# Multiplying the output gate's projection inside the second gated attention, in lumps between its score products

## The chip, the cores and the metric

The kernel runs on one core of one Trainium2 chip. The metric is the device time of one execution in microseconds (us); less is better. Before the change the median of three runs is 3658.01 us (3656.84 to 3659.85).

The core's engines take their instructions each from a queue of its own, in order, and wait for one another through semaphores: TensorE (PE; PEld is its weight load), VectorE (DVE), ScalarE (ACT), GpSimd (POOL) and SyncE (SP), which here only starts transfers.

## The reference, cut to what matters

The kernel computes two transformer blocks on 512 tokens of width 1024. The change lies in the second block, in its first branch, a gated linear attention with 8 heads of 128:

```python
h = rmsnorm(x, norm_mix_w[l])
proj = h @ w_in[l]
hq, hf, hi, hg, ... = split_cols(proj, IN_SIZES_2)
o_hg = hgrn2_mix(hq, hf, hi, lbs[l])
o_hg = (head_rms(o_hg).reshape(B, S, 1024) * hg_norm_w[l]
        * jax.nn.silu(hg))
```

`hq` and `hf` make the queries, the forget gates and the keys, `hi` the values. `hg`, the output gate, is used only at the end: its silu multiplies the heads' outputs. So the product that makes `hg`, 1024 by 1024 on 512 tokens, may stand anywhere ahead of that.

## The kernel before, in words

**Projections.** Activations lie transposed, 128 features to a partition tile, 512 tokens along the row. A projection (`linear_block`, line 594) makes one output tile of 128 features at a time. Its 128x1024 piece of weights is loaded by SP into one of two ring slots (512 KB); ACT rounds it to a high half (line 708), POOL subtracts to get the low half (line 754), and PE multiplies 24 times into one bank of PSUM: eight pairs "high weight with high and low input" and then eight "low weight with high input" (`low_last`, lines 562 to 570). DVE evicts the tile and scales it by the tokens' root (`c.r`, line 864). `mix2` (line 3229) lets the first projection, `w_hg`, make 24 tiles: 8 of queries, 8 of forget logits, 8 of the output gate. Then `linear_tokens` (line 909) makes the values; beside it ACT runs sigmoids for the forget gates and the 8 silus of the output gate (`silu_steps`, line 1438), and DVE the forget gates and keys.

**The attention.** `forget_attention` (line 1457) then runs in a block of its own. It works on two heads at a time, `a` and `a+1`, for a = 0, 2, 4, 6, and in each through seven levels that double the reach inside a chunk of 128 tokens. At a level, for each head: PE makes score products (`scores`, line 1528; four 128x128 products, each written as two instructions, at levels 0 to 4, line 1539; smaller ones at levels 5 and 6, line 1545). DVE takes what the level's mask allows out of PSUM (`masked`, line 1681), then multiplies decay into half of k and of q (line 1662) and grows the decay products (line 1664). PE's next level for that head waits for the DVE's multiplications (`moved`), and DVE's mask copy and multiplications wait for PE's products. The order on DVE is: copy and decay of head a, copy and decay of head a+1, next level.

**What is threaded in.** After the last level PE makes the diagonal products of the next pair (`diagonal`, line 1525) in banks 2, 6 and 4 in turn. While pair a runs its levels, PE also finishes pair a-2: transposes (`turn`, line 1553), chunk states (line 1563), outputs (lines 1573 and 1575), sums of squares (line 1582). ACT copies the transposes (line 1616), squares and copies the outputs (lines 1622, 1623), and takes the root of each head's sum of squares (`head_root`: a logarithm at line 1627 and an exponential at line 1629, into the spent tile of k). DVE sums the states (lines 1694, 1697). POOL multiplies each head's output by its gate (line 1723). At the start of the block SP loads the first two pieces of the next projection, ACT and POOL split the first (lines 1631, 1719). The block ends when every engine is done; the next projection follows.

The loop on PE that sets the order:

```python
for a in range(0, H, 2):
    for l in range(LV):
        scores(a, l)
        scores(a + 1, l)
        if l == LV - 1 and a + 2 < H:
            diagonal(a + 2)
            diagonal(a + 3)
        ...
```

Of the kernel before, what the change touches and what calls it, by code (L numbers as in the profile page):

```python
# [1022 lines left out]

class Convolution:
# [432 lines left out]
def forget_attention(c, q, k, F, v, out, gate, masks, masks_loaded, then):  # L1457
# [13 lines left out]
    BASE = (2, 6, 4)  # L1471
    with ExitStack() as ctx:
# [11 lines left out]
        summed, o_squared, o_free, o_summed, o_log, o_rstd, gated = (  # L1484
            tally("summed"), tally("o_squared"), tally("o_free"), tally("o_summed"), tally("o_log"), tally("o_rstd"),
# [25 lines left out]

        with nc.Block() as block:
            @block.sync
            def _(sp):
                for s, piece in enumerate(then):
                    sp.dma_start(c.ring[:, s * SLOT:s * SLOT + D], piece
                                 ).then_inc((c.slot0_loaded, c.slot1_loaded)[s].sem, 16)

            @block.tensor
            def _(pe):  # L1520
                def diagonal(h):
                    if h >= 3:
                        pe.wait_ge(base_kept.sem, base_kept.at(h - 2))
                    for j in range(NCH):
                        mm = pe.matmul(cut(c.ps[:, BASE[h % 3], :], j), cut(k(h), j), cut(q(h), j), start=True, stop=True)
                    mm.then_inc(diag_done.sem, 1)

                def scores(h, l):
                    w = 2 ** l
                    if l == 0:  # L1530
                        pe.wait_ge(q_made.sem, q_made.at(h + 1))
                    else:
                        pe.wait_ge(moved.sem, moved.at(move(h, l)))
                    if l < MASKED:
                        n = level(h, l) - 1
                        if n >= 2:
                            pe.wait_ge(kept.sem, kept.at(n - 1))
                        for j in range(NCH):
                            mm = pe.matmul(cut(c.ps[:, n % 2, :], j), cut(k(h), j), cut(q(h), j), start=True, stop=True)
                        mm.then_inc(level_done.sem, 1)  # L1540
                        return
                    for b in range(T // (2 * w)):
                        left, right = slice(2 * w * b, 2 * w * b + w), slice(2 * w * b + w, 2 * w * (b + 1))
                        rows = slice(2 * w * b % P, 2 * w * b % P + w)
                        mm = pe.matmul(c.ps[rows, BASE[h % 3], right], k(h)[:, left], q(h)[:, right], start=True, stop=True)
                    mm.then_inc(region_done.sem, 1)

                def turn(h):
                    pe.wait_ge(moved.sem, moved.at(move(h, LV)))
                    if h:  # L1550
                        pe.wait_ge(turn_kept.sem, turn_kept.at(h))
                    for j in range(CARRY):
                        mm = pe.transpose(cut(c.ps[:, 3, :], j), cut(k(h), j), c.ident)
                    mm.then_inc(turned.sem, 1)

                def states(h):
                    pe.wait_ge(turn_kept.sem, turn_kept.at(h + 1))
                    if h >= 2:
                        pe.wait_ge(o_log.sem, o_log.at(h // 2 * 2))
# [18 lines left out]
                def sum_squares(h):  # L1578
                    if h:
                        pe.wait_ge(o_log.sem, o_log.at(h))  # L1580
                    pe.wait_ge(o_squared.sem, o_squared.at(h + 1))
                    pe.matmul(c.ps[:, 7, :], c.ones, sq[:, h % 2, :], start=True, stop=True).then_inc(o_summed.sem, 1)
                diagonal(0)
# [27 lines left out]
            def _(act):  # L1611
                def keep_turn(h):
# [3 lines left out]
                    act.copy(kendT[:, h % 2, :], c.ps[:, 3, 0:CARRY * P]).then_inc(turn_kept.sem, 1)  # L1616
# [8 lines left out]
                def head_root(h):  # L1625
                    act.wait_ge(o_summed.sem, o_summed.at(h + 1))
                    act.activation(k(h), c.ps[:, 7, :], ACT.Ln, bias=c.eps[:], scale=1.0 / P).then_inc(o_log.sem, 1)
                    act.wait_ge(o_log.sem, o_log.at(h + 1))
                    act.activation(k(h), k(h), ACT.Exp, scale=-0.5).then_inc(o_rstd.sem, 1)
                act.wait_ge(c.slot0_loaded.sem, c.slot0_loaded.at(16))  # L1630
                act.copy(c.w_hi[:, 0:D], c.ring[:, 0:D]).then_inc(c.hi_done.sem, 1)
                for a in range(0, H, 2):
# [4 lines left out]
                    head_root(a)  # L1637
                    head_root(a + 1)
# [3 lines left out]
            def _(dve):  # L1642
                def decay(h, l):
# [32 lines left out]
                def keep_base(h):  # L1676
                    dve.wait_ge(region_done.sem, region_done.at(region(h, LV - 1)))
                    masked(h, MASKED, BASE[h % 3]).then_inc(base_kept.sem, 1)
# [36 lines left out]
            def _(pool):  # L1715
                pool.memset(A[:], 0.0).then_inc(zeroed.sem, 1)
                pool.sem_inc(c.lo_done.sem, 2)
                pool.wait_ge(c.hi_done.sem, c.hi_done.at(1))
                pool.tensor_tensor(c.w_lo[:, 0:D], c.ring[:, 0:D], c.w_hi[:, 0:D].bitcast(F32), ALU.subtract
                                   ).then_inc(c.lo_done.sem, 1)  # L1720
                for h in range(H):
                    pool.wait_ge(o_free.sem, o_free.at(h + 1))
                    pool.tensor_tensor(out(h), out(h), gate(h), ALU.mult).then_inc(gated.sem, 1)
                pool.wait_ge(gated.sem, gated.at(H))
    c.spend(1, zeroed)
    c.spend(H, diag_done, q_made, base_kept, turned, turn_kept, summed, o_squared, o_free, o_summed, o_log, o_rstd, gated)
# [6 lines left out]
    c.started = (2, 1)  # L1733
# [1495 lines left out]
def mix2(c, x_in, block, joint):  # L3229
# [3 lines left out]
    with ExitStack() as outer:  # L3233
# [3 lines left out]
        with ExitStack() as ctx:  # L3237
# [4 lines left out]
            linear(c, d["w_hg"], DT, 24, hh, hl, proj, then=first_pieces_tokens(d["w_hg_v"]), takes=x_in,  # L3242
                   loads=[(masks[:], d["level_masks"], masks_loaded)], run=block, head=False, tail=False, tokens_next=True)
            with ExitStack() as inner:
                F = c.sb(inner, "forget", [P, 8, T])
                with ExitStack() as gates:
# [4 lines left out]
                                  beside=(lambda dve: (vector(dve), scale(dve)), steps + silu_steps(c, g, 8) + [log_and_exp]),  # L3251
                                  run=block, head=False)
                joint.close()
                for t, n in ((c.a_ready, 2), (c.b_ready, 1), (c.act_done, 8), (c.dve_done, 8), (c.d_ready, 8),
                             (c.g_ready, 8), (c.h_ready, 1)):
                    t.close(n)
                forget_attention(c, lambda h: q[:, h, :], lambda h: f[:, h, :], lambda h: F[:, h, :], lambda j: v[:, j, :],
                                 lambda h: q[:, h, :], lambda h: g[:, h, :], masks, masks_loaded,
                                 first_pieces(d["w_branch_hg"]))
# [842 lines left out]
def layout(i):  # L4102
# [28 lines left out]
    out["w_hg"] = tiles_of(np.concatenate([w[:, 0:2048], w[:, 3072:4096]], axis=1))  # L4131
# [60 lines left out]
```

## Time and profile before

| | us |
|---|---|
| median of three runs | 3658.01 |
| lowest, highest | 3656.84, 3659.85 |
| span of the profiled execution | 3653.7 |
| PE busy, share of the span | 3534.0 (97%) |
| DVE busy, share of the span | 2019.5 (55%) |
| POOL busy, share of the span | 1657.0 (45%) |

The span runs from the first to the last instruction of one profiled execution; of that execution no other time was taken. The three timed runs lie 3.1 to 6.2 us above its span, the median 4.3 us. "Busy" counts an instruction from its start to its end; PE's instructions are pipelined, so that a busy PE can still take more. In the rows of the timeline a run of like instructions is merged: start, length of the whole run, engine, line, what it writes and reads, count, and in brackets the idle time ahead of it and what ended that.

### The profile page before, as it was taken

To read this page: it belongs to the slowest core of one execution; us is meant where nothing else is said; L and a number is where in the kernel's file an instruction comes from. 1 tells how busy PE (TensorE), PEld (TensorE's weight loads), DVE (VectorE), ACT (ScalarE), POOL (GpSimd) and SP (SyncE) were. 2 spreads that over 40 slices of the span, in tenths; PEclk is the share of its full clock that TensorE was granted. 3 is DMA by queue.
4 is the path that set the end of the run, shared out by engine and by line. 5 is a ranking of instruction groups with operands and counts; after the bars stand their busy time and mean duration, and the time that the engine had idled before them with its cause. 6 is when DMAs were issued, how large, how long until landed. Compare 5 with 4: busy or idle time off the path is not lost. (4 is left out here: it accounts for less than half of the span.)

```text
span 3653.7 us, 49938 instructions
## 1 busy us (share of the span) xinstructions
PE 3534.0 (97%) x17289; PEld 2972.2 (81%) x17289; DVE 2019.5 (55%) x3587; ACT 1391.4 (38%) x2163; POOL 1657.0 (45%) x828
## 2 busy tenths in 40 slices
PE   8899899999999999998899999999999999999999
PEld 6678688886678888887687778779999999888887
DVE  7825344403654440128416151468899992788887
ACT  3333332224653222231211342333349994333333
POOL 5344364444106444441343344536786776344321
PEclk9999999999999999999999999999999999999999
DMA  5133133232003322330132123234779997999997
GB/s 177 36 93 94 35 110 98 89 96 99 20 24 109 97 90 95 96 92 12 55 112 81 52 87 95 90 125 149 260 234 318 381 379 291 366 361 361 362 361 268
DMA packets 275170, 580.21 MB, mean 159 GB/s; under 512 B 119713, under 2 KB 153889, under 8 KB 273617
## 3 DMA queue, kind: packets, MB, share of 16 engines
q1 hardware_dynamic: 238160, 444.07, 37.2%
q0 software_dynamic: 36864, 134.23, 10.3%
q8 instruction: 88, 1.44, 0.2%
q14 instruction: 58, 0.47, 0.0%
HBM read 523.66 MB, written 54.56 MB: 158 GB/s over the span
## 5 line engine op out<-in xcount | busy, mean ns | idle before, releaser
L754 POOL TENSOR_TENSOR w_lo<-ring,w_hi 128x1024 fp32r<-128x1024 f32 (+1 forms) x176 | 455.2, 2587 | 637.7 <-ACT w_hi L708 637.7
L566 PE MATMUL ps<-h_hi,w_hi 128*128 128x512 f32 x1512 | 591.3, 391 | 2.5 <-DVE proj_ssd L864 1.3
L567 PE MATMUL ps<-h_lo,w_hi 128*128 128x512 f32 x1512 | 589.5, 390 | 0.0
L708 ACT CAST w_hi<-ring 128x1024 fp32r<-128x1024 f32 (+1 forms) x176 | 194.8, 1107 | 670.8 <-PE ps L570 639.8
L3712 POOL TENSOR_TENSOR w_lo<-ring,w_hi 128x1024 fp32r<-128x1024 f32 x142 | 358.8, 2531 | 149.1 <-ACT w_hi L3573 148.0
L3573 ACT CAST w_hi<-ring 128x1024 fp32r<-128x1024 f32 x270 | 283.0, 1048 | 315.2 <-PE ps L559 185.7
L3763 PE MATMUL ps<-h_hi,w_hi 128*128 128x384 f32 (+1 forms) x1152 | 399.2, 347 | 2.8 <-DVE h_lo L482 2.6
L3764 PE MATMUL ps<-h_lo,w_hi 128*128 128x384 f32 (+1 forms) x1152 | 394.1, 342 | 0.0
L570 PE MATMUL ps<-h_hi,w_lo 128*128 128x512 f32 x1512 | 373.4, 389 | 0.0
L566 PEld LDWEIGHTS ps<-h_hi,w_hi 128*128 128x128 f32 x1512 | 284.5, 188 | 63.7 <-issue 4.7
L3716 POOL DMA_INDIRECT xT<-in_expert_v,row_index x128 | 183.8, 1436 | 329.3 <-DVE ps L4011 316.4
L567 PEld LDWEIGHTS ps<-h_lo,w_hi 128*128 128x128 f32 x1512 | 284.6, 188 | 59.3 <-issue 0.5
L570 PEld LDWEIGHTS ps<-h_hi,w_lo 128*128 128x128 f32 x1512 | 283.9, 188 | 58.8
L2250 POOL TENSOR_TENSOR w_lo<-ring,w_hi 128x1024 fp32r<-128x1024 f32 x84 | 209.5, 2494 | 220.0 <-ACT w_hi L2219 220.0
L557 PE MATMUL ps<-w_hi,one_hots 128*128 128x512 f32 x768 | 299.4, 390 | 0.9 <-DVE one_hots L3997 0.9
L559 PE MATMUL ps<-w_hi,one_hots 128*128 128x512 f32 x768 | 299.0, 389 | 0.0
L558 PE MATMUL ps<-w_lo,one_hots 128*128 128x512 f32 x768 | 299.0, 389 | 0.0
L3767 PE MATMUL ps<-h_hi,w_lo 128*128 128x384 f32 (+1 forms) x1152 | 230.0, 341 | 1.8 <-POOL w_lo L3712 1.8
L3763 PEld LDWEIGHTS ps<-h_hi,w_hi 128*128 128x128 f32 x1152 | 217.2, 189 | 11.3 <-DVE h_lo L482 3.9
L862 DVE TENSOR_TENSOR xT<-xT,ps 128x512 f32<-128x512 f32 (+1 forms) x48 | 33.0, 688 | 347.5 <-PE ps L570 341.1
L3764 PEld LDWEIGHTS ps<-h_lo,w_hi 128*128 128x128 f32 x1152 | 217.5, 189 | 4.5
L3767 PEld LDWEIGHTS ps<-h_hi,w_lo 128*128 128x128 f32 x1152 | 203.3, 188 | 7.5 <-POOL w_lo L3712 2.4
(477 smaller groups left out, 7187.1 us busy)
## 6 DMA issues: line engine op xcount, KB each, us to landing
ring<-in_expert_u SPq DMA_DIRECT2D x128, 512.0 KB, 5.0
ring<-in_expert_v SPq DMA_DIRECT2D x128, 512.0 KB, 10.2
ring<-in_w_gate_up SPq DMA_DIRECT2D x88, 512.0 KB, 3.6
acts<-expert_gelu SPq DMA_DIRECT2D x128, 192.0 KB
gates<-peer_region SPq DMA_DIRECT2D x48, 512.0 KB, 8.4
peer_region<-acts SPq DMA_DIRECT2D x128, 192.0 KB, 7.6
peer_region<-gates SPq DMA_DIRECT2D x128, 192.0 KB, 8.7
ring<-in_w_down SPq DMA_DIRECT2D x32, 704.0 KB, 4.1
```

Of the source, the lines that this page charges most:

```text
L557: pe.matmul(out, w_hi, x_hi, start=start, stop=False)
L558: pe.matmul(out, w_hi, x_lo, start=False, stop=False)
L559: return pe.matmul(out, w_lo, x_hi, start=False, stop=stop)
L566: pe.matmul(out, w_hi[:, at], x_hi(k), start=start and k == 0, stop=False)
L567: pe.matmul(out, w_hi[:, at], x_lo(k), start=False, stop=False)
L570: mm = pe.matmul(out, w_lo[:, k * P:(k + 1) * P], x_hi(k), start=False, stop=stop and k == n - 1)
L754: pool.tensor_tensor(half(c.w_lo, s), raw(s), half(c.w_hi, s).bitcast(F32), ALU.subtract).then_inc(c.lo_done.sem, 1)
L3573: act.copy(at_slot(c.w_hi, i), at_slot(c.ring, i)).then_inc(c.hi_done.sem, 1)
L3712: pool.tensor_tensor(at_slot(c.w_lo, i), at_slot(c.ring, i), at_slot(c.w_hi, i).bitcast(F32), ALU.subtract).then_inc(c.lo_done.sem, 1)
L3763: pe.matmul(to, c.w_hi[:, at[k]], hh(k)[:, x0:T], start=k == 0, stop=False)
L3764: pe.matmul(to, c.w_hi[:, at[k]], hl(k)[:, x0:T], start=False, stop=False)
L3767: mm = pe.matmul(to, c.w_lo[:, at[k]], hh(k)[:, x0:T], start=False, stop=k == DT - 1)
```

## The change

The output gate's 8 tiles leave the projection `w_hg`, which keeps 16. They are made inside `forget_attention` by a new class, `Beside`: SP loads the 8 pieces (and after them the next projection's two), ACT rounds (`high`), POOL subtracts (`low`), PE multiplies, ACT copies the tile out of PSUM (`keep`, banks 3 and 4), POOL multiplies it by `c.r` (`scale`), ACT takes the silu. Twelve parts make a tile, each two matmuls; a table `FILL` says how many parts follow each score product. It has 16 entries of six parts, here called lumps: 12 matmuls, half a tile each.

Besides: the diagonals of a pair's second head lose the third bank (`BASE`), so that they wait for the last mask copy of the head two before, and stand after the sums of squares; the transposes move to bank 5; the silus leave the values' stage; the roots of heads 0 to 5 are put off: ACT only copies the sums (`keep_sum`), and takes one logarithm and one exponential over six heads (128x3072), after a switch of its function table, behind the sums of head 5 and ahead of the copies of the transposes of heads 6 and 7.

```diff
+class Beside:
+    PARTS = 12
...
+    def sync(self, sp):
+        c, nb = self.c, self.nb
+        for m in range(nb):
+            sp.wait_ge(c.lo_done.sem, c.lo_done.at(1 + m))
+            sp.dma_start(self.slot(c.ring, m), self.w[m, :, :]).then_inc(self.loaded[m % 2].sem, 16)
...
+    def products(self, pe, parts):
+        for n in range(self.part, self.part + parts):
+            m, k = n // self.PARTS, n % self.PARTS
...
+            if k == 0:
+                pe.wait_ge(c.hi_done.sem, c.hi_done.at(1 + m))
+                pe.wait_ge(c.bank_free.sem, c.bank_free.at(1 + m))
+            if k < DT:
+                w = self.slot(c.w_hi, m)[:, k * P:(k + 1) * P]
+                pe.matmul(out, w, self.hi(k), start=k == 0, stop=False)
+                pe.matmul(out, w, self.lo(k), start=False, stop=False)
+                continue
...
+    def keep(self, act, m):
+        act.wait_ge(c.piece_free.sem, c.piece_free.at(3 + m))
+        act.copy(self.dst(m), c.ps[:, self.banks[m % 2], :]).then_inc(c.bank_free.sem, 1)
+        if m + 2 < self.nb:
+            self.high(act, m + 2)
+    def scale(self, pool, m):
+        pool.wait_ge(c.bank_free.sem, c.bank_free.at(3 + m))
+        pool.tensor_tensor(self.dst(m), self.dst(m), c.r[:], ALU.mult).then_inc(self.scaled.sem, 1)
+        if m + 2 < self.nb:
+            self.low(pool, m + 2)
 def forget_attention(...)
-    BASE = (2, 6, 4)
+    BASE = (2, 6)
+        FILL = ((6, 0, 6, 0, 0, 6, 0, 0, 6, 0, 6, 0, 6, 0), (6, 0, 0, 0, 6, 0, 0, 6, 0, 0, 0, 6, 0, 0),
+                (6, 0, 0, 0, 6, 0, 0, 6, 0, 0, 0, 6, 0, 0), (6, 0, 0, 0, 6, 0, 0, 0, 0, 0, 0, 0, 0, 0))
                 for a in range(0, H, 2):
                     for l in range(LV):
                         scores(a, l)
+                        fill.products(pe, FILL[a // 2][2 * l])
                         scores(a + 1, l)
-                        if l == LV - 1 and a + 2 < H:
-                            diagonal(a + 2)
-                            diagonal(a + 3)
+                        fill.products(pe, FILL[a // 2][2 * l + 1])
...
+                    if a + 2 < H:
+                        diagonal(a + 2)
+                        diagonal(a + 3)
 (ACT)
+                act.preload_act_table(ACT.Silu)
+                fill.high(act, 0)
+                fill.high(act, 1)
+                fill.keep(act, 0)
+                fill.keep(act, 1)
+                fill.silu(act, 0)
...
+                for a in range(0, H - 2, 2):
                     keep_turn(a)
                     keep_turn(a + 1)
+                    fill.keep(act, 3 + a)
+                    fill.silu(act, 2 + a)
                     outputs(a)
                     outputs(a + 1)
...
+                    keep_sum(a)
+                    keep_sum(a + 1)
...
+                act.preload_act_table_set(LOG_AND_EXP)
+                head_root(0, H - 2)
+                keep_turn(H - 2)
+                keep_turn(H - 1)
+                fill.high(act, fill.nb)
...
 (mix2)
-            linear(c, d["w_hg"], DT, 24, hh, hl, proj, ...
+            linear(c, d["w_hg"], DT, 16, hh, hl, proj, ...
```

## Rows read from the trace of the kernel before

**Rows 1.** Busy by stretch: start:end length, PE PEld DVE ACT POOL, PEclk, DMA share, GB/s.

```profile
1480.00:1610.60 130.60, 130.60 (x578) 107.81 (x577) 17.01 (x26) 27.87 (x29) 59.93 (x26) 1.00 0.33 96
1610.60:1658.50 47.90, 45.99 (x199) 36.95 (x198) 22.17 (x33) 19.91 (x27) 18.00 (x8) 1.00 0.21 65
1658.50:1757.00 98.50, 82.98 (x729) 71.48 (x729) 93.09 (x242) 18.63 (x32) 12.16 (x8) 0.98 0.04 12
```

**Rows 2.** Timeline, DVE's evictions of `w_hg`'s tiles 21 and 24.

```profile
1594.65 0.69 DVE L864 TENSOR_TENSOR proj_hg<-ps,root 128x512 f32 x1 [4.73 <-PE ps L570]
...
1610.98 0.69 DVE L864 TENSOR_TENSOR proj_hg<-ps,root 128x512 f32 x1 [4.76 <-PE ps L570]
```

**Rows 3.** Groups by line, DVE, 1658.5 to 1757: mask copies and idle before.

```profile
L1681 DVE COPY_PREDICATED scores<-level_masks,ps 128x512 f32<-128x512 int32 x48 | 34.8, 726 | 2.8 <-PE ps L1539 2.7
```

**Rows 4.** Timeline, 1672 to 1676: a stretch of one level, both heads.

```profile
1672.89 1.16 PE L1539 MATMUL ps<-proj_hg 128*128 128x128 f32 x8 [0.34 <-DVE proj_hg L1662]
...
1674.29 0.71 DVE L1681 COPY_PREDICATED scores<-level_masks,ps 128x512 f32<-128x512 int32 x1
1674.31 0.97 PEld L1539 LDWEIGHTS ps<-proj_hg 128*128 128x128 f32 x8 [0.45 <-DVE proj_hg L1662]
...
1675.67 0.72 DVE L1681 COPY_PREDICATED scores<-level_masks,ps 128x512 f32<-128x512 int32 x1
```

**Rows 5.** Timeline, DVE's states between two mask copies.

```profile
1690.93 0.28 DVE L1697 COPY S<-ps 128x128 f32<-128x128 f32 x1
...
1691.89 0.72 DVE L1681 COPY_PREDICATED scores<-level_masks,ps 128x512 f32<-128x512 int32 x1
```

**Rows 6.** Timeline, the start of the attention.

```profile
1658.49 0.80 SPq L1516 DMA_DIRECT2D ring<-in_w_branch_hg  x2
...
1660.45 2.05 PE L1539 MATMUL ps<-proj_hg 128*128 128x128 f32 x16
...
1662.12 1.04 ACT L1631 CAST w_hi<-ring 128x1024 fp32r<-128x1024 f32 x1 [16.60 <-DMA ring<-in_w_branch_hg]
```

**Rows 7.** Timeline, POOL's two-operand instructions and DVE's beside them.

```profile
1662.28 0.74 DVE L1662 TENSOR_TENSOR proj_hg<-proj_hg,forget 128x256 f32<-128x256 f32 x2
...
1663.24 2.35 POOL L1719 TENSOR_TENSOR w_lo<-ring,w_hi 128x1024 fp32r<-128x1024 f32 x1 [2.94 <-ACT w_hi L1631]
1663.28 0.73 DVE L1681 COPY_PREDICATED scores<-level_masks,ps 128x512 f32<-128x512 int32 x1
1663.91 2.30 DVE L1662 TENSOR_TENSOR proj_hg<-proj_hg,forget 128x256 f32<-128x256 f32 x2
...
1747.57 1.27 POOL L1723 TENSOR_TENSOR proj_hg<-proj_hg 128x512 f32<-128x512 f32 x1 [19.31 <-ACT proj_hg L1623]
1748.03 1.43 DVE L1662 TENSOR_TENSOR proj_hg<-proj_hg,gate_products 128x256 f32<-128x256 f32 x2
```

**Rows 8.** Timeline, the second head's last mask copy and the next pair's first multiplications.

```profile
1682.12 0.71 DVE L1681 COPY_PREDICATED scores<-level_masks,ps 128x512 f32<-128x512 int32 x1
1682.74 1.27 DVE L1646 TENSOR_TENSOR proj_hg<-proj_hg,forget 128x512 f32<-128x512 f32 x2
```

**Rows 9.** Timeline, ACT: its table load, and the roots, output and transposes at the end.

```profile
1614.82 1.28 ACT L2938 ACT_TABLE_LOAD   x1
...
1750.67 0.58 ACT L1623 COPY proj_hg<-ps 128x512 f32<-128x512 f32 x1
...
1755.26 0.69 ACT L1627 ACTIVATE proj_hg<-ps,eps 128x512 f32<-128x512 f32 x1 [1.48 <-PE ps L1582]
...
1755.98 0.63 ACT L1629 ACTIVATE proj_hg<-proj_hg 128x512 f32<-128x512 f32 x1
1756.52 0.46 ACT L1616 COPY kendT<-ps 128x384 f32<-128x384 f32 x1
1757.12 0.52 PE L1553 MATMUL ps<-basic,proj_hg 128*128 128x128 f32 x3 [1.57 <-ACT kendT L1616]
```

**Rows 10.** Busy by stretch, columns as in Rows 1: where the clock fell.

```profile
1668.50:1680.00 11.50, 9.16 (x86) 7.91 (x86) 11.00 (x34) 0.00 (x0) 0.00 (x0) 0.86 0.01 1
```

More of the change, by code:

```diff
@@ L1454, in scaled, with forget_attention @@
     return program
-def forget_attention(c, q, k, F, v, out, gate, masks, masks_loaded, then):
+def forget_attention(c, q, k, F, v, out, roots, gate, masks, masks_loaded, fill):
     nc = c.nc
     H, LV, MASKED = 8, 7, 5
-    BASE = (2, 6, 4)
+    BASE = (2, 6)
     with ExitStack() as ctx:
@@ L1514, in _ @@
             def _(sp):
-                for s, piece in enumerate(then):
-                    sp.dma_start(c.ring[:, s * SLOT:s * SLOT + D], piece
-                                 ).then_inc((c.slot0_loaded, c.slot1_loaded)[s].sem, 16)
+                fill.sync(sp)
             @block.tensor
@@ L1544, in scores @@
                         rows = slice(2 * w * b % P, 2 * w * b % P + w)
-                        mm = pe.matmul(c.ps[rows, BASE[h % 3], right], k(h)[:, left], q(h)[:, right], start=True, stop=True)
+                        mm = pe.matmul(c.ps[rows, BASE[h % 2], right], k(h)[:, left], q(h)[:, right], start=True, stop=True)
                     mm.then_inc(region_done.sem, 1)
@@ L1615, in keep_turn @@
                         act.wait_ge(s_summed.sem, s_summed.at(h - 1))
[L1616 removed]
+                    act.copy(kendT[:, h % 2, :], c.ps[:, 5, 0:CARRY * P]).then_inc(turn_kept.sem, 1)
                 def outputs(h):
@@ L1631, in _, with head_root @@
-                act.copy(c.w_hi[:, 0:D], c.ring[:, 0:D]).then_inc(c.hi_done.sem, 1)
-                for a in range(0, H, 2):
+                    act.copy(k(h), c.ps[:, 7, :]).then_inc(sum_kept.sem, 1)
+                def head_root(h, n=1):
+                    act.wait_ge(sum_kept.sem, sum_kept.at(h + n))
+                    act.activation(roots(h, n), roots(h, n), ACT.Ln, bias=c.eps[:], scale=1.0 / P).then_inc(o_log.sem, n)
+                    act.wait_ge(o_log.sem, o_log.at(h + n))
+                    act.activation(roots(h, n), roots(h, n), ACT.Exp, scale=-0.5).then_inc(o_rstd.sem, n)
@@ L1639, in _ @@
+                keep_turn(H - 1)
+                fill.high(act, fill.nb)
+                outputs(H - 2)
+                outputs(H - 1)
+                keep_sum(H - 2)
+                head_root(H - 2)
+                keep_sum(H - 1)
+                head_root(H - 1)
                 act.wait_ge(o_rstd.sem, o_rstd.at(H))
@@ L1732, in forget_attention @@
     c.spend(CARRY * H, s_made)
-    c.started = (2, 1)
+    fill.close()
 class Decayed:
@@ L3241, in mix2 @@
             masks_loaded = c.tally("masks_loaded")
-            linear(c, d["w_hg"], DT, 24, hh, hl, proj, then=first_pieces_tokens(d["w_hg_v"]), takes=x_in,
+            linear(c, d["w_hg"], DT, 16, hh, hl, proj, then=first_pieces_tokens(d["w_hg_v"]), takes=x_in,
                    loads=[(masks[:], d["level_masks"], masks_loaded)], run=block, head=False, tail=False, tokens_next=True)
@@ L4130, in layout @@
     w = i["w_in_2"][0]
-    out["w_hg"] = tiles_of(np.concatenate([w[:, 0:2048], w[:, 3072:4096]], axis=1))
+    out["w_hg"] = tiles_of(w[:, 0:2048])
+    out["w_hg_g"] = tiles_of(w[:, 3072:4096])
     out["w_hg_v"] = wide_tiles_of(w[:, 2048:3072])
```

122 lines of the change are left out of this document (93 added, 29 removed).

## The prediction, made before the changed kernel ran

> **What bounds the kernel now.** I read the busy times by stretch first, then the timeline of the stretches that the change touches. In the stretch of `w_hg` and in that of the values PE is busy for 130.60 of 130.60 and 45.99 of 47.90 us [rows 1]: whatever PE doesn't multiply there is saved in full, and nothing that other engines shed there is worth anything. In the attention it is the other way round: DVE is busy 93.09 of 98.50 us, PE 82.98 (and its weight load, which is nearer to what PE must issue, 71.48) [rows 1]. DVE's 48 mask copies waited for PE's score products for only 2.7 us in all [rows 3], while each group of score products waits for DVE [rows 4]. So the change moves work from a stretch where PE is the bound into one where DVE is, with PE right behind it.
>
> What the reader is to see in [rows 4] is how tight that is. One head's level takes DVE 1.38 us (from the mask copy at 1674.29 to that at 1675.67). PE issues a group of scores in 0.97, so it has 0.45 us to spare before the next. A group that starts at 1672.89 is ready at 1674.05 and is taken at 1674.29: 0.24 us of slack.
>
> **The sum, part by part.**
>
> *Removed.* From the eviction of tile 21 to that of tile 24 pass 1610.98 - 1594.65 = 16.33 us, so 5.44 a tile [rows 2]. Eight tiles leave a stretch in which PE is never idle: -43.5 us. The 8 evictions, casts and subtractions that leave with them lay beside PE and are worth nothing; nor are the 8 silus taken from ACT in the values' stage, where PE is the bound too. (There the sigmoids now come two to a piece, not three; DVE's 22.17 us of work in 47.90 cover that.)
>
> *Lumps.* A lump is half a tile: 2.72 us of PE, 16 of them. PE is in order, so one behind `scores(a, l)` holds back `scores(a+1, l)`, and with it DVE, which is at that head's copy by then. Off go PE's spare 0.45 and the slack 0.24 [rows 4]: 2.03 us a lump, 32.5 in all. Three lumps (level 2 of a = 2, 4, 6) stand where DVE has states to add, 1691.89 - 1690.93 = 0.96 us that need nothing of PE's next scores [rows 5]: -2.9, so **+29.6**. No row shows such a lump. Bounds: 22.4, if a lump takes the spare time of both heads' scores (2.72 - 0.90 - 0.24, and the states), and 43.5, if nothing covers it. I stay with the value from the order of the queues.
>
> *First lump.* Its weights are loaded in the block: the transfer starts at 1658.49, ACT's cast begins at 1662.12 and takes 1.04 [rows 6]. PE could start the lump at about 1661.4 (half of the 2.05 us of both heads' scores behind 1660.45) and gets weights at 1663.2: **+1.8** (0 to 3.6). Later pieces are asked for a whole tile ahead and cost nothing: the DMA share there is 0.04 [rows 1].
>
> *POOL beside DVE.* Eight subtractions and eight scalings come to POOL within the block. [Rows 7] show what that does: the subtraction runs from 1663.24 to 1665.59; DVE's mask copy beside it takes its usual 0.73, but the two multiplications that follow take 2.30 instead of 0.74 and end just behind POOL. So POOL's two-operand instruction holds DVE's. It cost 1.56 of its 2.35 us; a 1.27 us multiplication by POOL cost 1.43 - 0.74 = 0.69. POOL starts on a tile as soon as ACT has copied it, 0.58 us behind the lump's end [rows 9], which is when DVE gets its scores back. Subtractions 0 and 1 fall into the wait for the first lump; 6 are left: 6 x 1.56 + 8 x 0.69 = 14.9, less the 1.56 that the block has now: **+13.3**. Bounds: -1.6, if all fall into waits of DVE, and 6 x 2.35 + 8 x 1.27 - 1.6 = 22.7, if each holds it throughout. The two rows are of the same instructions in the same block, so I take their value.
>
> The Trainium skill ("SBUF — State Buffer", Who interferes with whom) says that a VectorE instruction with two SBUF inputs and a GpSimd one that reads SBUF exclude each other, and the later one waits for all of the other. By the page alone the term would be the upper bound and the time 9.4 us more; the mask copy, with one SBUF input, passes in the row as the page has it.
>
> *Diagonals.* The second head's diagonals must now wait for the mask copy of the head two before, which ends at 1682.83; with 1.16 us for such a group [rows 4] they are ready at 1683.99. DVE's second multiplication of the pair starts at about 1683.4 now, half way through the 1.27 us [rows 8]. 0.6 us, three times: **+1.8** (0 to 3.5).
>
> *End of the block.* Now ACT goes from the sum of head 5 (1755.26) to the first transposes' copy (1756.52) in 1.26 us [rows 9], and PE's next transposes wait for that copy. In its place come a copy of 0.58, a table load of 1.28 [rows 9], and a logarithm and an exponential on 3072 columns. 512 columns take 0.63 [rows 9] and 1024 take 1.04 [rows 6], 0.41 per 512 more: 2.7 us each. That makes 7.2 us, 6.0 more, and nothing hides it: PE has only transposes, states and outputs of the last pair left, which need that copy, and so has DVE. The last two sums are also copied first: 0.6. **+6.6** (5.5 to 8). The two extra pieces' cast on ACT lies in its wait for the outputs. The silus' own table load at the start lies in ACT's wait for the first piece [rows 6].
>
> *Clock.* PE's clock now falls once in this block, behind the hold of [rows 7], when PE had little to do: 0.86 over 11.5 us, or 3.2 us at 1.2 instead of 2.4 GHz [rows 10], worth 1.6 us where PE is waited for. With longer waits of PE for a held DVE I take one more: **+1.6** (-1.6 to 8).
>
> Sum: -43.5 + 29.6 + 1.8 + 13.3 + 1.8 + 6.6 + 1.6 = +11.2 us. On the profiled execution's span, 3653.7, that is 3664.9; the median of the runs lies 4.3 above the span, and I add the difference to the median: 3658.0 + 11.2 = **3669.2**.
>
> **Rivals.** 0.2% is 7.3 us, about what a measurement of this kernel can tell from no change.
>
> 1. *POOL's instructions fall into DVE's waits.* DVE waits 2 us at each lump anyway. If POOL's two instructions per tile mostly lie there, their term is -1.6 instead of 13.3 and the sum -3.7: 3654.3, no change. For it: 16 waits. Against it: POOL's turn comes behind the tile's end, not in the lump.
>
> 2. *PE becomes the bound, and the lumps fill its gaps (faster).* DVE's lag is caught up while PE works, so that lumps, holds, late weights and diagonals all share PE's idle time. That is 98.50 - 82.98 = 15.5 us by its matmuls, or 27.0 by its weight loads [rows 1]. The block would grow by 43.5 less that, 16.5 to 28.0, and the end's 6.6: between 20.4 and 8.9 faster, in the middle 3643. It decides where a lump with all that comes beside it costs less than (43.5 - 6.6 - 7.3) / 16 = 1.85 us. Against it: DVE is busy 94% of the block and has nothing else to do during a lump, so what it loses isn't caught up.
>
> 3. *The clock falls at most tiles.* If each of six holds by a subtraction lets PE's clock fall as in [rows 10], the lump behind it runs at half speed for 3.2 us: six times 1.6 instead of once, 8.0 more: 3677.
>
> **How the numbers follow.** The forecast has 0.56, rival 1 0.20, rival 2 0.12, rival 3 0.12. Faster by over 0.2% is rival 2: 0.12. Within 0.2% are rival 1 and 0.02 of the forecast's lower edge: 0.22. Slower is the rest: 0.66. The forecast's own range is 3660 to 3679, mostly POOL's term between 5 and 20. The range reaches down over rival 1 to the slow end of rival 2 (3649) and up over rival 3 with a lump term some 6 us higher: 3650 to 3683. Most of rival 2, and the case in which nothing covers the lumps, are left out.
>
> **What would show it.** Right: the stretch of `w_hg` is 43 to 44 us shorter; the attention's block takes some 55 us more; DVE's mask copies wait for PE about 2 us behind each lump, 20 to 30 in all; multiplications at line 1662's place last up to 2.7 us behind each subtraction by POOL; the copy of head 6's transposes stands 7 us behind the sum of head 5. Wrong: a block that grows by under 40 us (lumps or holds hidden), PE's weight load over 85% busy there (rival 2), or the granted clock under 0.95 in it (rival 3).

## The result, and the profile after

| us | before | after |
|---|---|---|
| median of the runs (4 and 4, same chip) | 3658.93 | 3674.32 |
| lowest, highest | 3656.84, 3661.48 | 3671.51, 3676.50 |
| span of the profiled execution | 3653.7 | 3669.7 |
| DVE busy | 2019.5 | 2035.5 |
| POOL busy | 1657.0 | 1671.1 |

The ratio is 1.0044 (1.0032 to 1.0056): 15.4 us slower, more than the 0.2% that can be told from no change. The forecast had the sign (0.66 for slower) and its range holds the time; its point, 3669.2, is 5 us low. The spans differ by 16.0, about as the medians do, so the two traces can be set against each other.

The table of stretches of the kernel after (columns as in [rows 1]): the rest of `w_hg`, the values, the attention up to its last mask copy, and its end.

```profile
1480.00:1567.00 87.00, 87.00 (x386) 71.67 (x384) 11.32 (x18) 19.27 (x21) 40.79 (x18) 1.00 0.32 97
1567.00:1614.60 47.60, 45.93 (x199) 36.93 (x197) 23.34 (x33) 13.06 (x18) 18.90 (x7) 1.00 0.21 64
1614.60:1764.00 149.40, 128.02 (x921) 109.23 (x921) 111.03 (x242) 31.03 (x50) 40.73 (x23) 0.95 0.11 36
1764.00:1786.30 22.30, 9.77 (x47) 7.72 (x47) 1.98 (x6) 14.06 (x16) 4.88 (x3) 0.77 0.00 1
```

Against [rows 1], the stretch of `w_hg` is shorter and PE never idles in what is left of it. The values take as long as before, with fewer silus on ACT. In the attention nobody is full any more: DVE is busy 111 of 149 us, PE 128, its weight load 73%. Before, DVE was busy 94% of it. So the block has become a chain in which PE and DVE wait for each other.

The marks that bound the block, from the timelines of both kernels: the last eviction of `w_hg` in the kernel after (before: 1610.98, [rows 2]), and DVE's first work on the next projection's input, once in the kernel before and once after.

```profile
1567.32 0.69 DVE L864 TENSOR_TENSOR proj_hg<-ps,root 128x512 f32 x1 [4.77 <-PE ps L570]
...
1786.85 1.41 DVE L477 SCALAR_TENSOR_TENSOR whole<-proj_hg,cols_sb 128x512 f32<-128x512 f32 x2 [9.57 <-PEq L1604]
```

```profile
1769.98 1.41 DVE L477 SCALAR_TENSOR_TENSOR whole<-proj_hg,cols_sb 128x512 f32<-128x512 f32 x2 [8.29 <-PEq L1512]
```

43.7 us are gained at the first mark, and at the second the kernel is 16.9 us late: the block and its end grew by 60.5. What follows the second mark takes 1882.8 to 1889.3 us from one profiled execution to the next in every kernel of this study, though its code is the same in all. Where a few us matter below, this second mark is the sharper measure; it is called **the end mark**. It is read from one execution of each kernel, and what lies ahead of the attention shifts it too: DVE's first work on the first pair starts between 1615.6 and 1617.9 in the changed kernels, whose code is the same up to there. So the length of **the loop**, from that start to the end of the last mask copy, is given beside it where it decides: 96.5 us before, 148.0 after. What lies between the loop and the mark is called **the end**: 13.7 us before, 22.9 after.

Where the 60 us are, by groups of instructions of DVE from 1605 to 1770: what of the loop's work the change slows. The kernel before (its mask copies are [rows 3]):

```profile
L1662 DVE TENSOR_TENSOR proj_hg<-proj_hg,gate_products 128x256 f32<-128x256 f32 x96 | 37.8, 433 | 0.0
...
L1664 DVE TENSOR_TENSOR gate_products<-gate_products 128x128 f32<-128x128 f32 (+4 forms) x40 | 11.3, 282 | 0.0
...
L1662 DVE TENSOR_TENSOR proj_hg<-proj_hg,forget 128x256 f32<-128x256 f32 x16 | 7.5, 511 | 0.0
...
L1646 DVE TENSOR_TENSOR proj_hg<-proj_hg,forget 128x512 f32<-128x512 f32 x8 | 5.2, 677 | 1.9 <-PE ps L1525 1.9
```

The kernel after:

```profile
L1786 DVE TENSOR_TENSOR proj_hg<-proj_hg,gate_products 128x256 f32<-128x256 f32 x96 | 52.6, 590 | 6.8 <-PE ps L1635 6.8
L1805 DVE COPY_PREDICATED scores<-level_masks,ps 128x512 f32<-128x512 int32 x48 | 35.3, 736 | 27.9 <-PE ps L1629 27.9
L1788 DVE TENSOR_TENSOR gate_products<-gate_products 128x128 f32<-128x128 f32 (+4 forms) x40 | 10.4, 260 | 0.0
L1770 DVE TENSOR_TENSOR proj_hg<-proj_hg,forget 128x512 f32<-128x512 f32 x8 | 9.4, 1200 | 3.7 <-PE ps L1615 3.7
L1786 DVE TENSOR_TENSOR proj_hg<-proj_hg,forget 128x256 f32<-128x256 f32 x16 | 6.2, 430 | 0.0
```

Two columns answer two steps of the sum. The last column is DVE's waits for PE: 27.9 + 6.8 + 3.7 = 38.4 against 2.8 + 1.9 = 4.7 before, **+33.7**. The busy column is what POOL's reads do to DVE's multiplications: 52.6 + 10.4 + 9.4 + 6.2 = 78.6 against 61.8, **+16.8**, while the 48 mask copies beside them are unchanged (35.3 against 34.8). The rest, some 9 us, is the end of the block.

One lump and one hold, from the timeline of the kernel after:

```profile
1618.11 1.04 ACT L1059 CAST w_hi<-ring 128x1024 fp32r<-128x1024 f32 x1 [2.23 <-DMA ring<-in_w_hg_g]
...
1622.08 1.95 PE L1629 MATMUL ps<-proj_hg 128*128 128x128 f32 x16
1623.17 0.75 DVE L1805 COPY_PREDICATED scores<-level_masks,ps 128x512 f32<-128x512 int32 x1 [3.58 <-PE ps L1629]
...
1627.46 1.27 POOL L1104 TENSOR_TENSOR proj_hg<-proj_hg,root 128x512 f32<-128x512 f32 x1 [3.28 <-ACT proj_hg L1097]
...
1628.33 3.17 DVE L1786 TENSOR_TENSOR proj_hg<-proj_hg,gate_products 128x256 f32<-128x256 f32 x2
1628.69 2.52 POOL L1064 TENSOR_TENSOR w_lo<-ring,w_hi 128x1024 fp32r<-128x1024 f32 x1
...
1631.55 2.07 PE L1629 MATMUL ps<-proj_hg 128*128 128x128 f32 x8 [3.01 <-DVE proj_hg L1786]
...
1633.28 0.77 PE L1083 MATMUL ps<-h_hi,w_hi 128*128 128x512 f32 x1
```

The first lump waits for its weights (cast until 1619.15) and DVE for the scores behind it, 3.58 us. When the tile is done, POOL scales it (1627.46) and at once subtracts the next low half (1628.69). DVE's two multiplications, 0.74 together when alone, take 3.17: the first gets through when the scaling ends, the second waits for all of the subtraction. PE, which needs both, has nothing to do for 3.0 us. Its granted clock falls to the lower of its two levels (1.2 instead of 2.4 GHz), so that the next lump starts with a matmul of 0.77 us, where the first lump's took 0.50. The granted clock by stretch, at the three longest falls of the kernel after:

```profile
1630.00:1638.00 8.00, 6.45 (x20) 5.48 (x21) 4.62 (x10) 0.00 (x0) 1.21 (x1) 0.57 0.21 68
1657.50:1665.00 7.50, 5.76 (x22) 5.34 (x23) 4.65 (x9) 0.00 (x0) 0.69 (x1) 0.54 0.23 70
1767.00:1777.50 10.50, 5.16 (x24) 4.93 (x25) 1.98 (x6) 5.26 (x5) 2.34 (x1) 0.51 0.00 1
```

The third lies in the end of the block, whose timeline in the kernel after is this (before: [rows 9]):

```profile
1762.95 0.58 ACT L1721 COPY proj_hg<-ps 128x512 f32<-128x512 f32 x1 [2.25 <-PE ps L1673]
1763.56 1.28 ACT L1750 ACT_TABLE_LOAD   x1
1764.85 2.85 ACT L1725 ACTIVATE proj_hg<-proj_hg,eps 128x3072 f32<-128x3072 f32 x1
1767.80 2.76 ACT L1727 ACTIVATE proj_hg<-proj_hg 128x3072 f32<-128x3072 f32 x1
1770.47 0.46 ACT L1710 COPY kendT<-ps 128x384 f32<-128x384 f32 x1
...
1771.03 0.87 PE L1644 MATMUL ps<-basic,proj_hg 128*128 128x128 f32 x3 [7.78 <-issue]
```

From the sum of head 5 to the first transposes' copy 7.5 us pass, 1.26 before; PE waits 7.8 us for that copy and then works at half speed. ACT's first square of the last pair's outputs, before and after:

```profile
1762.12 0.60 ACT L1622 ACTIVATE sq<-ps 128x512 f32<-128x512 f32 x1 [3.97 <-PE ps L1575]
```

```profile
1778.36 0.60 ACT L1716 ACTIVATE sq<-ps 128x512 f32<-128x512 f32 x1 [5.00 <-PE ps L1666]
```

From the transposes' copy to that square the same work takes 5.6 us before (from 1756.52, [rows 9]) and 7.9 after (from 1770.47).

### The profile page after: what moved, and what is told of

Read it like the earlier page. It is cut to its first block and busy times, and to the rows that moved or that the text cites. A ratio compares the mean times of both kernels' runs of the same rounds, so it can differ in the third digit from the quotient of the medians.

```text
span 3669.7 us, 49894 instructions
## 1 busy us (share of the span) xinstructions
PE 3541.6 (97%) x17289; PEld 2979.0 (81%) x17289; DVE 2035.5 (55%) x3579; ACT 1398.3 (38%) x2169; POOL 1671.1 (46%) x836
## 3 DMA queue, kind: packets, MB, share of 16 engines
q0 software_dynamic: 36864, 134.23, 10.2%
## 5 line engine op out<-in xcount | busy, mean ns | idle before, releaser
L754 POOL TENSOR_TENSOR w_lo<-ring,w_hi 128x1024 fp32r<-128x1024 f32 (+1 forms) x168 | 435.2, 2591 | 613.4 <-ACT w_hi L708 613.4
L566 PE MATMUL ps<-h_hi,w_hi 128*128 128x512 f32 x1448 | 566.8, 391 | 2.5 <-DVE proj_ssd L864 1.3
L567 PE MATMUL ps<-h_lo,w_hi 128*128 128x512 f32 x1448 | 564.7, 390 | 0.0
L708 ACT CAST w_hi<-ring 128x1024 fp32r<-128x1024 f32 (+1 forms) x168 | 186.3, 1110 | 635.7 <-PE ps L570 600.6
L570 PE MATMUL ps<-h_hi,w_lo 128*128 128x512 f32 x1448 | 357.6, 389 | 0.0
L566 PEld LDWEIGHTS ps<-h_hi,w_hi 128*128 128x128 f32 x1448 | 272.6, 188 | 61.0 <-issue 4.7
L567 PEld LDWEIGHTS ps<-h_lo,w_hi 128*128 128x128 f32 x1448 | 272.5, 188 | 56.9 <-issue 0.5
L570 PEld LDWEIGHTS ps<-h_hi,w_lo 128*128 128x128 f32 x1448 | 271.9, 188 | 56.3
L3902 PEld LDWEIGHTS ps<-h_hi,w_hi 128*128 128x128 f32 x1152 | 217.3, 189 | 11.3 <-DVE h_lo L482 3.8
L3903 PEld LDWEIGHTS ps<-h_lo,w_hi 128*128 128x128 f32 x1152 | 217.6, 189 | 4.5
L3906 PEld LDWEIGHTS ps<-h_hi,w_lo 128*128 128x128 f32 x1152 | 203.2, 188 | 7.5 <-POOL w_lo L3851 2.4
## 6 DMA issues: line engine op xcount, KB each, us to landing
ring<-in_expert_v SPq DMA_DIRECT2D x128, 512.0 KB, 10.2
```

The costliest lines, as they stand in the source:

```text
L566: pe.matmul(out, w_hi[:, at], x_hi(k), start=start and k == 0, stop=False)
L567: pe.matmul(out, w_hi[:, at], x_lo(k), start=False, stop=False)
L570: mm = pe.matmul(out, w_lo[:, k * P:(k + 1) * P], x_hi(k), start=False, stop=stop and k == n - 1)
L754: pool.tensor_tensor(half(c.w_lo, s), raw(s), half(c.w_hi, s).bitcast(F32), ALU.subtract).then_inc(c.lo_done.sem, 1)
L3902: pe.matmul(to, c.w_hi[:, at[k]], hh(k)[:, x0:T], start=k == 0, stop=False)
L3903: pe.matmul(to, c.w_hi[:, at[k]], hl(k)[:, x0:T], start=False, stop=False)
```

## The experiments

Theory: what PE multiplies in a lump delays DVE by the lump's length less PE's spare time (some 30 us in all), POOL's subtractions hold DVE's multiplications (some 14), and ACT's roots hold back the last pair (6 to 9). The rivals of the prediction are tested with it. Each kernel ran beside the kernel before on the same chip; "after" in the end mark's column is 1786.85.

| kernel | median | ratio to before (95%) | end mark | against after |
|---|---|---|---|---|
| e1_spread | 3659.68 | 1.0003 (0.9993 to 1.0013) | 1768.54 | -18.3 |
| e2_two_matmuls | 3647.72 | 0.9974 (0.9965 to 0.9984) | 1760.35 | -26.5 |
| e3_memset | 3662.59 | 1.0011 (1.0002 to 1.0021) | 1772.59 | -14.3 |
| e4_turns_first | 3670.86 | 1.0035 (1.0022 to 1.0047) | 1779.93 | -6.9 |
| e5_spread_turns | 3656.86 | 0.9994 (0.9985 to 1.0003) | 1766.52 | -20.3 |
| e6_low_by_dve | 3654.04 | 0.9987 (0.9978 to 0.9996) | 1766.61 | -20.2 |
| e7_first_lump | 3652.27 | 0.9983 (0.9974 to 0.9992) | 1763.11 | -23.7 |
| e8_first_lump_dve | 3651.15 | 0.9982 (0.9973 to 0.9991) | 1763.16 | -23.7 |

By the medians, each set against the kernel before on its own chip (after: +15.4), the kernels gain 0.6 to 4.4 us less on after than by the mark: e1 13.9, e2 25.9, e3 11.0, e4 2.8, and e5 to e8 16.8, 19.6, 20.8 and 21.9.

### e1_spread: the same parts, in small pieces

```diff
-        FILL = ((6, 0, 6, 0, 0, 6, 0, 0, 6, 0, 6, 0, 6, 0), (6, 0, 0, 0, 6, 0, 0, 6, 0, 0, 0, 6, 0, 0),
-                (6, 0, 0, 0, 6, 0, 0, 6, 0, 0, 0, 6, 0, 0), (6, 0, 0, 0, 6, 0, 0, 0, 0, 0, 0, 0, 0, 0))
+        FILL = ((0, 0, 3, 3, 3, 3, 3, 3, 3, 3, 3, 3, 3, 3), (2, 1, 2, 1, 2, 1, 2, 1, 2, 2, 2, 2, 2, 2),
+                (2, 1, 2, 1, 2, 1, 2, 1, 2, 2, 2, 2, 2, 2), (2, 1, 2, 1, 2, 1, 2, 1, 0, 0, 0, 0, 0, 0))
```

> The same 96 parts, but one to three behind nearly every score product instead of sixteen lumps of six; nothing else changes. Theory (a lump costs because it is longer than the 0.69 us that a score product can be late): 12 places of three parts cost 1.36 - 0.69 = 0.67 us each, 20 places of two 0.22, the places of one nothing, 12 us in all instead of the 30 to 34 us for which DVE now waits. So some 18 us less than the changed kernel: about 3656. Rival (PE is the bound, its 43.5 us of added work cost the same wherever they stand): within 5 us of the changed kernel, 3670 to 3676.

Measured 3659.68, no change from before, and 3.7 us over the theory's time; the end mark comes 18.3 us earlier, as the theory has it. (The table has 24 places of two parts, not 20; by the same sum that is 13 us, not 12.) The same groups of DVE in this kernel:

```profile
L1786 DVE TENSOR_TENSOR proj_hg<-proj_hg,gate_products 128x256 f32<-128x256 f32 x96 | 45.0, 510 | 3.1 <-PE ps L1635 3.0
L1805 DVE COPY_PREDICATED scores<-level_masks,ps 128x512 f32<-128x512 int32 x48 | 35.1, 732 | 7.0 <-PE ps L1629 7.0
L1788 DVE TENSOR_TENSOR gate_products<-gate_products 128x128 f32<-128x128 f32 (+4 forms) x40 | 15.7, 393 | 0.0
L1786 DVE TENSOR_TENSOR proj_hg<-proj_hg,forget 128x256 f32<-128x256 f32 x16 | 11.2, 741 | 0.0
L1770 DVE TENSOR_TENSOR proj_hg<-proj_hg,forget 128x512 f32<-128x512 f32 x8 | 10.1, 1272 | 5.9 <-PE ps L1615 5.9
```

The waits fall from 38.4 to 16.0 us, the mask copies' alone from 27.9 to 7.0. POOL's holds stay (82.0 busy against 78.6). PE has just as many matmuls in the block, so it isn't the work but its size in one piece that DVE waited for: at one to three parts (0.45 to 1.36 us) PE's spare time in each head's level takes most of it, at six (2.72) it can't. That also rules out rival 2, by which PE's amount of work would set the length of the block: the amount is the same here.

Two other things differ in this run. The clock doesn't fall in its loop, as it does twice in after's; but e3 below keeps the lumps of six, has no fall in the loop either, and waits 36.8 us. And the first lump no longer waits for its weights; e7 puts it back, and its loop is no longer than that of e5, which has e1's table.

### e2_two_matmuls: lumps of next to no length

```diff
-                pe.matmul(out, w, self.hi(k), start=k == 0, stop=False)
-                pe.matmul(out, w, self.lo(k), start=False, stop=False)
+                if k == 0:
+                    pe.matmul(out, w, self.hi(k), start=True, stop=False)
...
-            for j in (2 * (k - DT), 2 * (k - DT) + 1):
+            for j in (DT - 1,) if k == self.PARTS - 1 else ():
```

> Leaves out all but three of each gate tile's 24 matmuls (the gate is wrong); loads, casts, subtractions, copies and waits stay. That takes 8 x 21 x 0.227 = 38 us from PE inside the attention. Theory (PE's lumps and POOL's holds add up on DVE): DVE's waits behind lumps go, 30 us, and POOL's holds stay about 16 us: 3644. Rival (the holds are the cause, and the waits behind lumps largely stand in the same time): under 15 us less, 3660 or more.

Measured 3647.72, the end mark 26.5 us earlier (the loop 27.7 shorter). The mask copies' wait is near that of before, and the holds stay: the four groups of multiplications are busy 78.2 us, 78.6 in after.

```profile
L1786 DVE TENSOR_TENSOR proj_hg<-proj_hg,gate_products 128x256 f32<-128x256 f32 x96 | 48.6, 546 | 0.8 <-PE ps L1635 0.8
L1805 DVE COPY_PREDICATED scores<-level_masks,ps 128x512 f32<-128x512 int32 x48 | 34.8, 726 | 5.2 <-PE ps L1629 5.1
L1788 DVE TENSOR_TENSOR gate_products<-gate_products 128x128 f32<-128x128 f32 (+4 forms) x40 | 13.5, 337 | 0.0
L1786 DVE TENSOR_TENSOR proj_hg<-proj_hg,forget 128x256 f32<-128x256 f32 x16 | 9.9, 661 | 0.0
L1770 DVE TENSOR_TENSOR proj_hg<-proj_hg,forget 128x512 f32<-128x512 f32 x8 | 6.2, 774 | 5.0 <-PE ps L1615 5.0
```

So the lumps, late first weights included, cost at least 26.5. PE has less to do here, and its clock fell for 10.2 us twice and 3.4 once in the block, so score products at full speed might show a little more; no run has that.

### e3_memset: POOL writes instead of subtracting

```diff
     def low(self, pool, m):
         c = self.c
         pool.wait_ge(c.hi_done.sem, c.hi_done.at(1 + m))
+        if m < self.nb:
+            pool.memset(self.slot(c.w_lo, m).bitcast(F32), 0.0).then_inc(c.lo_done.sem, 1)
+            return
```

> POOL writes zeros over the low halves of the gate's eight weight pieces instead of subtracting (leaves out the low half of the gate's weights): as many instructions in the same places, but they read nothing. Theory (a subtraction holds DVE because both read SBUF twice at once): DVE's multiplications beside it take their usual 0.4 us, six holds of 2.15 us go, and 11 to 13 us with them: 3662. Rival (the holds stand in the shade of PE's lumps): the waits for PE grow by as much, the time falls by under 4 us.

Measured 3662.59; the end mark 14.3 us earlier. Nearly the same waits as after (36.8 us in all, 38.4 in after), shorter multiplications (busy 65.5, 78.6 in after): 13.1 us of holds go, and they don't come back as waits.

```profile
L1789 DVE TENSOR_TENSOR proj_hg<-proj_hg,gate_products 128x256 f32<-128x256 f32 x96 | 40.7, 465 | 8.0 <-PE ps L1638 8.0
L1808 DVE COPY_PREDICATED scores<-level_masks,ps 128x512 f32<-128x512 int32 x48 | 35.3, 735 | 26.1 <-PE ps L1632 26.1
L1791 DVE TENSOR_TENSOR gate_products<-gate_products 128x128 f32<-128x128 f32 (+4 forms) x40 | 11.5, 287 | 0.0
L1773 DVE TENSOR_TENSOR proj_hg<-proj_hg,forget 128x512 f32<-128x512 f32 x8 | 7.3, 929 | 2.7 <-PE ps L1618 2.7
L1789 DVE TENSOR_TENSOR proj_hg<-proj_hg,forget 128x256 f32<-128x256 f32 x16 | 6.0, 416 | 0.0
```

The granted clock in the loop of e1 and in that of this kernel (columns as in [rows 1]):

```profile
1614.60:1745.00 130.40, 121.33 (x921) 103.05 (x921) 114.71 (x242) 30.56 (x50) 42.70 (x23) 1.00 0.14 41
```

```profile
1614.60:1749.00 134.40, 122.76 (x921) 104.61 (x921) 97.68 (x242) 30.79 (x50) 28.21 (x23) 1.00 0.13 40
```

Both are at full clock throughout; the waits are 16.0 us there and 36.8 here. So the clock isn't what the small pieces of e1 gained.

The same place as in the timeline of after, in this kernel:

```profile
1628.33 1.04 DVE L1789 TENSOR_TENSOR proj_hg<-proj_hg,gate_products 128x256 f32<-128x256 f32 x2
1628.68 0.96 POOL L1065 MEMSET w_lo<- 128x1024 f32 x1
```

The pair takes 1.04 instead of 3.17; the memset lies wholly beside DVE's instructions and holds none. So it is not POOL's being busy, nor its writing, that holds DVE; what the memset lacks is the subtraction's two operands to read. Rival 1, by which the subtractions lie in DVE's waits anyway, gave less than 4 us for this edit: it falls.

### e4_turns_first: the last transposes' copies ahead of the roots

```diff
-                act.preload_act_table_set(LOG_AND_EXP)
-                head_root(0, H - 2)
                 keep_turn(H - 2)
                 keep_turn(H - 1)
+                act.preload_act_table_set(LOG_AND_EXP)
+                head_root(0, H - 2)
```

> ACT copies the transposes of heads 6 and 7 before the table switch and the roots of heads 0 to 5 instead of behind them. Theory (the end of the block waits for that copy): the copy moves from 7.5 us behind head 5's sum to under 1, the roots fall into the wait for the last outputs and delay those by about 1 us, and PE's clock need not fall: 6 us less, 3668. Rival (the roots are in the way wherever they stand, since the last outputs' squares wait for them on ACT): under 2 us less.

Measured 3670.86: by the medians a gain of 2.8, between the theory's 6 and the rival's 2. Of the 6.9 us at the end mark 3.9 are the end's (from the last mask copy's end to the mark 19.0 us, 22.9 in after, 13.7 before); 3 are the loop's, which this edit doesn't touch: of after's two falls of the clock in it, of 6.8 us each, one of 3.4 is left in this execution (the loop is 144.5 us long, 148.0 in after). ACT's timeline in this kernel shows why not more came back:

```profile
1760.44 0.48 ACT L1710 COPY kendT<-ps 128x384 f32<-128x384 f32 x1
...
1762.07 1.28 ACT L1752 ACT_TABLE_LOAD   x1
...
1769.92 0.59 ACT L1716 ACTIVATE sq<-ps 128x512 f32<-128x512 f32 x1
```

The transposes' copies no longer wait, but the table and the roots now end at 1769.1 and the cast of the next projection's piece behind them at 1770.0, and the last pair's first output is squared only then: the wait has moved from the transposes to the outputs.

### e5_spread_turns: both

The edits of e1 and e4 together.

> Both edits that shortened the block: parts of one to three behind nearly every score product, and ACT's copies of the last transposes ahead of the table switch and the six heads' roots. Theory (the two lie in different stretches and add up): the block was 18.3 us shorter by the first and 6.9 by the second, so the next projection should start some 25 us earlier than in the changed kernel, at 1762 us, 8 us ahead of the kernel before; about 3652 in time, faster than both. Rival (with the spread, the end of the block waits for something else than the copies): the second edit gives under 3 us, 3657 or more.

Measured 3656.86, the rival's number and not the theory's 3652; at the end mark 1766.5, not 1762. The rival's reason doesn't hold, though. The end is 4.4 us shorter than in e1 (19.2 against 23.6, as in e4), but only 2.0 of it reach the mark: the loop takes 1.3 us longer than in e1 and starts 1.1 later, with a fall of the clock of 3.4 us at 1624.9 that e1 didn't have. e4's 3 us in the loop don't come again: e1's loop had no clock fall to lose.

### e6_low_by_dve: DVE subtracts itself

On top of e5, POOL keeps the first two subtractions and DVE does the other six between levels:

```diff
-        if m + 2 < self.nb:
-            self.low(pool, m + 2)
...
+        LOWS = {(0, 4): 2, (0, 6): 3, (2, 1): 4, (2, 6): 5, (4, 2): 6, (4, 6): 7}
...
+                        if (a, l) in LOWS:
+                            dve.wait_ge(c.lo_done.sem, c.lo_done.at(2 + LOWS[a, l]))
+                            fill.low(dve, LOWS[a, l])
```

> As the run with both edits, and DVE makes the low halves of the gate's weight pieces 2 to 7 itself, a level or two behind the tile whose slot they take; POOL keeps the first two, the scalings and the heads' gates. Theory (POOL's subtraction costs DVE 2.15 us of waiting, while DVE would take some 1.2 us for it, by its 0.69 us for 512 columns): six times 1 us less, 5 to 6 us below the run with both edits, about 3647. Rival (DVE then waits for ACT's cast, or what POOL held was cover for PE's products anyway): within 2 us of the run with both edits.

Measured 3654.04 beside 3656.86 of e5, but with the end mark in the same place (1766.61 against 1766.52): by the mark the rival's outcome. One such subtraction in the timeline of this kernel:

```profile
1639.94 1.21 DVE L1064 TENSOR_TENSOR w_lo<-ring,w_hi 128x1024 fp32r<-128x1024 f32 x1
```

Six times 1.21 is 7.3 us of work for DVE. The holds, each instruction's time above the median of its kind in the kernel before, summed over the loop, fall from 26.7 to 15.4; DVE's waits for PE grow from 17.4 to 21.3. So the 11.3 us saved are spent, 7.3 on the subtractions and 3.9 on waits; the loop is 130.9 us long, 130.6 in e5. The medians differ by 2.8 us, between the theory and the rival; these two traces don't show where that comes from.

### e7_first_lump: the first lump back at the start, roots in three pieces

On top of e5: the first pair's row of `FILL` begins with one lump of six, where DVE has little to do yet; the logarithm and the exponential become functions of their own, and the roots of heads 0 to 5 are cut so that the last two heads' outputs come between them (the cast of the next projection's piece moves up to stand right behind the last silu).

```diff
-        FILL = ((0, 0, 3, 3, 3, 3, 3, 3, 3, 3, 3, 3, 3, 3), ...
+        FILL = ((6, 0, 3, 3, 3, 3, 3, 3, 2, 2, 2, 2, 2, 2), ...
...
-                head_root(0, H - 2)
-                fill.high(act, fill.nb)
+                logarithm(0, H - 2)
                 outputs(H - 2)
+                exponential(0, 3)
                 outputs(H - 1)
+                exponential(3, 3)
```

> As the run with both edits, and two more: the first lump of six goes back to its place behind the first score product (the other parts of the first pair stand two or three to a place), and at the end ACT takes only the logarithm over six heads ahead of the last outputs, the exponential in two halves behind each of them, and casts the next projection's piece earlier. Theory (the first lump costs little, because DVE waits for the first two subtractions there anyway, and without it PE's clock fell; the last outputs wait for ACT's roots): 2 to 3 us at the start and 3 to 4 at the end, the next projection starts at about 1761 us; 3651 in time. Rival (the start and the end are set by other waits): within 2 us of the run with both edits.

Measured 3652.27, near the expected 3651, with the end mark at 1763.11 instead of 1761. The end is 16.6 us (19.2 in e5): 2.6 of the 3.4 us that the mark gained on e5. Of the rest 0.6 lies ahead of the loop, where this kernel is no different. The lump at the start gained nothing (the loop took 130.4 us, 130.6 in e5).

### e8_first_lump_dve: e7 with DVE's subtractions

> As the run before it, with DVE making the low halves 2 to 7. Theory (what hid the gain of this edit before was the fall of PE's clock at the start): 4 us below the run before it. Rival (DVE's own subtraction costs as much as POOL's hold, since a hold in part covers a wait for PE): within 2 us of it.

Measured 3651.15, 1.1 us below e7; the end mark at 1763.16, where e7 has it: within the rival's 2 us. But this execution's loop starts 1.8 us later than e7's, ahead of all that the edit touches, and is 2.4 us shorter (128.0 against 130.4; the end is 0.6 longer). So the edit did save DVE time here, though less than the 4 us expected: the holds fall from 24.6 to 13.4, of which the subtractions take 7.3 and DVE's waits 1.2, where in e6 they took 3.9.

e6, e7 and e8 beat both kernels, but by little: 0.13 to 0.18% under before, with intervals that leave out 1. Of the 43.7 us that the projection gave up, e7 keeps 1769.98 - 1763.11 = 6.9.

## Why the prediction was right, and where it was off

*Removed, -43.5.* Right: -43.7 at the eviction, and PE never idle in what is left.

*Lumps 29.6, first lump 1.8, diagonals 1.8, clock 1.6: 34.8 in all.* DVE's waits grew by 33.7. Line by line: mask copies +25.1 and multiplications that wait for the scores that read their operands +6.8, predicted only as mask copies; diagonals +1.8 (3.7 - 1.9), as predicted. e2 shows that lumps and first weights make up at least 26.5, predicted 31.4, e1 that their length does it. The way of costing, length less PE's spare time and slack, stood in size, not lump by lump: DVE's waits behind the sixteen lumps add up to some 30 us, but run from none (at 1645.68, where POOL's hold takes the time) to 3.94 (at 1633.28, under the slow clock), where 2.03 was taken for most. That such errors made up for one another is in part luck. The diagonals' number is luck: 0.6 was taken three times, for the pairs 2, 4 and 6, but pair 2 waits 1.60, under the slow clock, and the pairs 4 and 6 not at all, since POOL holds DVE there for 1.0 to 3.2 us; the other 0.20 is pair 0's.

*POOL, +13.3.* This is the first term mis-sized: 16.8 by busy time, 16.3 by each instruction's time above the median of its kind in the kernel before. "It cost 1.56 of its 2.35 us" was taken from the one subtraction of [rows 7], where a mask copy happened to cover the first 0.7 us. Here the subtraction comes straight behind the scaling, and the mask copy is spent beside the scaling: the scaling costs 0.27 to 0.29 in five of its eight turns and 0.99 to 1.10 in three, 4.5 in all where 5.5 were taken, and each of the six subtractions 2.14 to 2.21, 13.0 where 9.4 were taken. The page's rule (the Trainium skill, "SBUF — State Buffer", Who interferes with whom) has the later one wait for all of the other. The pair of 3.17 us agrees, as does e3's memset, which the page says takes no part; its upper bound of 22.7 didn't come because mask copies and waits still cover part.

*End of the block, +6.6.* This is the second one: +9.2. The copy, the table and the two long functions are nearly as priced (7.5 us from the sum to the transposes' copy, 6.3 more than before, 6.0 forecast), and from the first square to the mark it is 0.6 more, as forecast for the last two sums. What was left out is that PE, idle for those 7.8 us, is at half clock from 1767.1 to 1777.3, through the 6 us of transposes, states and outputs up to the first square, which take 7.9 us from the copy instead of 5.6: the 2.3 that are missing. The prediction's clock term was set in the loop alone.

*Clock, +1.6 for one more fall of 3.2 us.* In the loop there were two falls, as forecast, but of 6.8 us each, and a third of 10.2 at the end. Their cost is inside the waits and the end above. An estimate from e4, whose edit lies behind the loop: 10.2 us less at half clock went with a loop 3.5 us shorter. After has 10.2 us more at half clock in the loop than before (13.7 against 3.4), so some 3.5 us, twice the 1.6 taken. Rival 3 wanted one at most holds; four of the six subtractions passed without one.

The signs that the prediction named came: a stretch of `w_hg` shorter by 43.7; a block longer by 60 (55 forecast); mask copies waiting 27.9 (20 to 30 forecast); pairs of multiplications of 3.2 us, longer than the 2.7 named; the copy 7.5 us behind the sum. Its counter-signs didn't: PE's weight load is at 73%, the clock at 0.95, just where rival 3 would have begun. By the steps the sum is -43.7 + 33.7 + 16.8 + 9.2 = +16.0; the medians say +15.4, the end mark +16.9.

Two things were argued only. What each clock fall costs wasn't tried alone: no edit changed it and nothing else. And the diagonals' third bank couldn't be given back by itself, since the projection takes the bank.

## What to carry to other kernels

Work moved from a stretch where an engine is full to one where it has gaps is free only in pieces that fit a single gap: the gaps here added up to 15 us and more, but each was 0.7, and the same matmuls cost 14 to 18 us less in pieces of one to three parts than in pieces of six. Count beside it what the moved work brings to the other engines, here POOL's reads against a full DVE, and where the waiting chain's engine goes slow after a wait. And look at the end of a block by itself: what an engine puts off to there has nothing left to hide behind.

## What the runs showed of the hardware that wasn't expected

- When POOL has two instructions back to back, DVE's waiting multiplication runs once between them and the next one then waits for the whole second: held for 0.27 and 2.15 us in the pair of 3.17.
- The same subtraction takes POOL 2.5 us in the loop and DVE 1.21, and held DVE 2.15: done by DVE itself it takes less of DVE's time than POOL's help does. What that saves is partly lost to waits for PE: the loop gained nothing in e6 and 2.4 us in e8.
- A POOL memset of the same size (0.96 us) beside DVE's two-operand multiplications held none of them, in any of the six places where the subtraction did.
- Around an idle of PE of 7.8 us the clock was at half for 10.2, around one of 3.0 for 6.8; two waits of PE of 2.3 us behind other holds left it up. The wait's length alone doesn't tell: in e4 the same wait of 3.0 us left the clock up, and the kernel before has a fall of 3.4 us behind a wait of 2.0.
